# Query product over both x parts, paired output tiles behind attention, and squares gathered on VectorE in a two-layer encoder step

## What was changed

- Query projection: the product of a pair's query weights (high part) with both parts of x is one run of 8 matmuls over 2x194 columns, where it was 16 of 194. The two halves of the bank then have to be added: ScalarE copies the second half to SBUF (`query_low`), VectorE adds the first half to it, and the staging reads the sum.
- Output product of attention: its 8 tiles go to other banks, two pairs of them share one bank; 6 instead of 5 tiles have their first 7 head pairs multiplied ahead of the last one, and one of them moves between the transposes of two items of the last pair.
- Sums of squares: in norm0, norm_v and norm_y the squares of the first 6 or 7 tiles are added on VectorE into `gathered`, and TensorE multiplies the sum with ones once; in norm_u VectorE adds all 8 in one reduction.
- The last norm: ScalarE multiplies x by the gain beside the squares, and VectorE multiplies by the factors in three pieces instead of eight.
- Order: the table of the square root is loaded three tiles before the end of the down product instead of ahead of it; weights of two more up units are split ahead of the root of the norm.

```diff
             pe.wait_ge(proj_staged, q)
         out = psum[:, proj_bank(p, r), :width]
-        for part in range(2):
+        if r == 2:
+            both = psum[:, proj_bank(p, r), :2 * width]
+            for k in range(KT):
+                pe.matmul(both, weights(n, k)[0], gx[:, :, k, cols], start=k == 0, stop=False, skip_group_check=True)
+        for part in range(0 if r == 2 else 2):
             for k in range(KT):
                 pe.matmul(out, weights(n, k)[0], gx[:, part, k, cols], start=part == 0 and k == 0, stop=False)
         for k in range(KT):
-            mm = pe.matmul(out, weights(n, k)[1], gx_b[:, k, cols], start=False, stop=k == KT - 1)
+            mm = pe.matmul(out, weights(n, k)[1], gx_b[:, k, cols], start=False, stop=k == KT - 1,
+                           skip_group_check=r == 2)
         mm.then_inc(unit_used if r else proj_mm, 1)
...
             if r == 1:
                 dve.wait_ge(k_stored, 16 * p)
-        dve.scalar_tensor_tensor(stage[:, r, :n], psum[:, proj_bank(p, r), :n], HD ** -0.5 if r == 2 else 1.0,
+        if r == 2:
+            dve.wait_ge(q_low, p + 1)
+            dve.tensor_tensor(q_sum[:, :], psum[:, proj_bank(p, r), :n], q_sum[:, :], ALU.add).then_inc(q_sum_made, 1)
+            dve.wait_ge(q_sum_made, p + 1)
+        source = q_sum[:, :] if r == 2 else psum[:, proj_bank(p, r), :n]
+        dve.scalar_tensor_tensor(stage[:, r, :n], source, HD ** -0.5 if r == 2 else 1.0,
                                  rs_row[:, start:start + n], ALU.mult, ALU.mult).then_inc(proj_staged, 1)
+    q_low, q_sum_made = sem("q_low"), sem("q_sum_made")
+    def query_low(act, p):
+        act.wait_ge(unit_used, U_KQ + 2 * p + 2)
+        if p:
+            act.wait_ge(proj_staged, 3 * p)
+        act.activation(q_sum[:, :], psum[:, proj_bank(p, 2), NQ:2 * NQ], ACT.Copy).then_inc(q_low, 1)
...
                     mm.then_inc(pv_done, 1)
-    WO_BANKS = (4, 0, 1, 2, 3, 5, 6, 4)
-    WO_EARLY = 5
+    WO_PLACES = ((4, 0), (4, 1), (0, 0), (0, 1), (1, 0), (2, 0), (3, 0), (5, 0))
+    WO_EARLY = 6
     WO_PACE = 2
+    UP_READY = 6
...
         pe.wait_ge(raw_in[raw_slot(n)], 16 * loads_to(n))
         pe.wait_ge(gaps, 1)
-        pe.wait_ge(o_out, pairs[-1] + 1)
+        bank, side = WO_PLACES[d]
         for k in pairs:
-            mm = pe.matmul(psum[:, WO_BANKS[d], :N0], w_raw[raw_slot(n)][:, k * P:(k + 1) * P],
-                           o_full[:, k, :], start=k == 0, stop=k == PAIRS - 1)
+            pe.wait_ge(o_out, k + 1)
+            mm = pe.matmul(psum[:, bank, side * N0:(side + 1) * N0], w_raw[raw_slot(n)][:, k * P:(k + 1) * P],
+                           o_full[:, k, :], start=k == 0 and side == 0, stop=k == PAIRS - 1,
+                           skip_group_check=True)
         return mm
...
     def wo_rest_pe(pe):
         for d in range(KT):
-            if d == KT - 1:
-                pe.wait_ge(wo_out, 1)
             wo_pe(pe, d, range(PAIRS - 1, PAIRS) if d < WO_EARLY else range(PAIRS)).then_inc(unit_used, 1)
-            norm0.sums(pe, {4: (0, 1), 5: (2,), 6: (3, 4), 7: (5,)}.get(d, ()))
+            norm0.sums(pe, {5: (0, 1), 6: (2, 3), 7: (4, 5)}.get(d, ()))
+        pe.wait_ge(wo_out, 4)
...
             if more:
                 proj_pe(pe, p + 1, 1)
+            else:
+                wo_pe(pe, 1, range(PAIRS - 1))
             turn_pe(pe, 4 * p + 1)
...
             else:
                 pe.wait_ge(max_done, ITEMS - 1)
-                wo_pe(pe, 1, range(PAIRS - 1))
+                wo_pe(pe, 2, range(PAIRS - 1))
             weigh_pe(pe, 2 * p)
             turn_pe(pe, 4 * p + 2)
             if not more:
-                wo_pe(pe, 2, range(PAIRS - 1))
+                wo_pe(pe, 4, range(PAIRS - 1))
             turn_pe(pe, 4 * p + 3)
             if not more:
                 pe.wait_ge(max_done, ITEMS)
-                wo_pe(pe, 3, range(PAIRS - 1))
+                wo_pe(pe, 5, range(PAIRS - 1))
         weigh_pe(pe, 2 * PAIRS - 1)
-        wo_pe(pe, 4, range(PAIRS - 1))
+        wo_pe(pe, 3, range(PAIRS - 1))
...
                 splits.up_to(U_KQ + 2 * p + 5)
                 exponentials(act, 4 * p + 2)
+            if more:
+                query_low(act, p + 1)
             exponentials(act, 4 * p + 3)
...
             self.hl, self.b, self.x_ready, self.late = hl, b, x_ready, late
+        gather = 0
         def squares(self, act, d):
...
             if self.at + d >= SQUARES:
                 act.wait_ge(n_sum, self.at + d - SQUARES + 1)
-            act.activation(sq[:, d % SQUARES, :self.n], self.x[:, d, :], ACT.Square).then_inc(n_sq, 1)
+            into = gathered[:, :self.n] if self.gather and d == 0 else sq[:, d % SQUARES, :self.n]
+            act.activation(into, self.x[:, d, :], ACT.Square).then_inc(n_sq, 1)
+        def gather_square(self, dve, d):
+            if 1 <= d < self.gather:
+                dve.wait_ge(n_sq, self.at + d + 1)
+                if d > 1:
+                    dve.wait_ge(n_sum, self.at + d)
+                dve.tensor_tensor(gathered[:, :self.n], gathered[:, :self.n], sq[:, d % SQUARES, :self.n], ALU.add)\
+                    .then_inc(n_sum, 2 if d == 1 else 1)
         def sums(self, pe, tiles=range(KT)):
             for d in tiles:
+                if d < self.gather:
+                    continue
+                if self.gather and d == self.gather:
+                    pe.wait_ge(n_sum, self.at + d)
+                    pe.matmul(psum[:, NORM_BANK, :self.n], ones[:, :], gathered[:, :self.n], start=True, stop=False)
                 pe.wait_ge(n_sq, self.at + d + 1)
...
                 self.late.brief_act(act, d)
-        def act_after(self, act):
+        def act_after(self, act, splits=None, ahead_to=0):
             if self.late:
...
             if self.late:
                 self.late.brief_act(act, KT - 1)
+                splits.up_to(ahead_to)
             self.root(act)
...
             if self.late:
                 self.late.dve_beside(dve, d)
+            if d:
+                self.gather_square(dve, d - 1)
...
             if self.late:
                 self.late.dve_after(dve)
+            self.gather_square(dve, KT - 1)
...
             self.low(dve, KT - 1)
+    own_gathered = sem("own_gathered")
+    class LastNorm(Norm):
+        def act_beside(self, act, d):
+            g = self.gain * KT + d
+            self.squares(act, d)
+            act.activation(normed[:, d, :self.n], self.x[:, d, :], ACT.Copy, scale=gains[:, g:g + 1]).then_inc(y_gain, 1)
+        def act_after(self, act):
+            self.squares(act, KT - 1)
+            g = self.gain * KT + KT - 1
+            act.activation(normed[:, KT - 1, :self.n], self.x[:, KT - 1, :], ACT.Copy, scale=gains[:, g:g + 1])\
+                .then_inc(y_gain, 1)
+            self.root(act)
+        def scale_all(self, dve):
+            for lo, hi in TRIPLES:
+                dve.wait_ge(y_gain, hi)
+                dve.tensor_tensor(normed[:, lo:hi, :self.n], normed[:, lo:hi, :self.n],
+                                  rs[:, None, :self.n].to_broadcast([P, hi - lo, self.n]), ALU.mult).then_inc(y_made, 1)
+    y_gain, y_made = sem("y_gain"), sem("y_made")
     class OwnNorm(LateNorm):
-        def sums(self, pe, tiles=range(KT)):
-            pe.wait_ge(n_sq, self.at + KT)
-            for d in tiles:
-                pe.matmul(psum[:, NORM_BANK, :self.n], ones[:, :], u[:, d, :], start=d == 0, stop=d == KT - 1)\
-                    .then_inc(n_sum, 1)
+        def gather_all(self, dve):
+            dve.wait_ge(n_sq, self.at + KT)
+            dve.tensor_reduce(gathered[:, :self.n], u[:, :, :].rearrange("p d n -> p n d"), mybir.AxisListType.X,
+                              ALU.add).then_inc(own_gathered, 1)
+        def sums(self, pe):
+            pe.wait_ge(own_gathered, 1)
+            pe.matmul(psum[:, NORM_BANK, :self.n], ones[:, :], gathered[:, :self.n], start=True, stop=True)\
+                .then_inc(n_sum, KT)
...
                     act.activation(act_hl[:, j - 3, 0, :m], prod[:, c3 % 2, :m], ACT.Copy).then_inc(act_hi, 1)
                     act.activation(act_b[:, j - 3, :m], prod[:, c3 % 2, :m], ACT.Copy).then_inc(act_bf, 1)
-            sqrt_table(act)
             for d in range(KT):
...
                 if d:
                     norm_out.act_beside(act, d - 1)
+                if d == KT - 3:
+                    sqrt_table(act)
                 splits.up_to(ahead(self.down0 + last_part(d)))
...
         splits.up_to(U_GU + 1)
         for i in range(4):
+            if i == 1:
+                norm_u.gather_all(dve)
             for d in (2 * i, 2 * i + 1):
...
     late1 = LateNorm(3, 3, 1, x1, N1, 3, *late_parts(N1), go_ready)
     norm1 = Norm(3, 4, 1, x1, N1, 3, h1_hl, h1_b, go_ready, late1)
-    norm_y = Norm(4, 0, 2, x1, N1, 4, None, None, lambda e, d: e.wait_ge(down_out, KT + d + 1))
+    norm_y = LastNorm(4, 0, 2, x1, N1, 4, None, None, lambda e, d: e.wait_ge(down_out, KT + d + 1))
```

(28 more changed lines are left out.)

## The program it belongs to

```python
D_MODEL, SEQ, DEC_SEQ, PAST_LEN, CHUNK = 1024, 1024, 32, 256, 64
N_HEADS, PAST_CHUNKS, D_FF = 16, 8, 2816

def rms_norm(x, g):
    return x * rsqrt(mean(x * x, axis=-1) + EPS) * g

def band_attn(h, w_qkv, table, w_o):              # each chunk of 64 sees itself and 8 chunks before
    q, k, v = split(h @ w_qkv, 3)
    s = q_c @ k_c.T * HEAD_DIM ** -0.5 + bias      # a learned, clipped relative bias
    p = softmax(where(valid, s, NEG))
    return (p @ v_c) @ w_o

def gmlp(h, w_in, v_gain, w_s, b_s, w_out):
    u, v = split(gelu(h @ w_in), 2)
    return (u * (mask(w_s) @ rms_norm(v, v_gain) + b_s)) @ w_out

def conv_ffn(h, hist, w_up, conv_w, conv_b, w_down):
    gate, val = split(causal_conv3(h @ w_up, hist) + conv_b, 2)
    return (silu(gate) * val) @ w_down

for i in range(2):
    x = x + mixer[i](rms_norm(x, ln_mix[i]))
    x = x + conv_ffn(rms_norm(x, ln_ffn[i]))
y = rms_norm(x, ln_final)
```

## Where the time went without the edit

| what | value |
|---|---|
| measured time, median (lowest to highest of three) | 614.02 us (604.51 to 617.23) |
| the profiled execution: its own time, its span | 603.05 us, 601.1 us |
| spans of the 8 cores | 594.3 to 601.1 us |
| granted TensorE clock, mean of a core | 0.985 to 0.994 |
| busy share: TensorE, its weight loads, VectorE, ScalarE | 95%, 83%, 73%, 62% |
| HBM read, rate over the span | 113.20 MB, 192 GB/s |
| chain that ended last: TensorE, VectorE, ScalarE, issue, DMA | 71%, 12%, 11%, 3%, 2% |
| attention loop | 79 to 240 us |
| attention's output product and first norm | 240 to 260 us |
| feed-forward 0: up, down | 256 to 372 us, 372 to 413 us |
| gated MLP | 413 to 477 us |
| feed-forward 1: up, down, last norm | 477 to 561 us, 561 to 594 us, 594 to 601 us |
| a product of 8 fp32r matmuls of 392 columns, by the chain of waits | 1.45 us |
| a PSUM tile added on VectorE, 128x194 | 0.35 us |

### One profiled run, no edit

The page is one execution under the profiler, slowest core; times in us unless marked ns, Lnnn a source line. Parts: engine busy times, 40 slices in busy tenths (PEclk is TensorE's granted clock), DMA queues, the critical chain, the costliest instruction groups (busy, mean ns, idle before and its releaser), DMA issues.

```text
span 601.1 us, 11808 instructions; the slowest of 8 cores (594.3 to 601.1 us)
## 1 busy us (share of the span) xinstructions
PE 573.7 (95%) x4436; PEld 496.0 (83%) x4436; DVE 440.9 (73%) x948; ACT 369.7 (62%) x781; POOL 40.0 (7%) x79
## 2 busy tenths in 40 slices
PE   5999999999999999999999998999999999999795
PEld 3565577888888878889999996999987999999694
DVE  5743136887877874589999998852896689998883
ACT  6532145555654644778788777833775788888760
POOL 0330001122221210000000000001000000000000
PEclk9999999999999999999999999899999999999898
DMA  8571332233232344776566665974869989998801
GB/s 236 168 230 54 124 104 80 80 128 114 90 107 86 116 126 151 212 245 211 212 245 247 238 236 182 277 261 144 319 218 307 337 295 309 307 316 263 297 3 37
DMA packets 35112, 115.88 MB, mean 193 GB/s; under 512 B 4688, under 2 KB 5872, under 8 KB 34928
## 3 DMA queue, kind: packets, MB, share of 16 engines
q1 hardware_dynamic: 31168, 102.46, 51.3%
q0 software_dynamic: 3696, 12.52, 7.0%
q10 hardware_dynamic: 192, 0.15, 0.1%
HBM read 113.20 MB, written 1.92 MB: 192 GB/s over the span
## 4 chain that ended last, share of the span: by engine, by line
PE 71%; DVE 12%; ACT 11%; issue 3%; DMA 2%; DVEq 0%; ACTq 0%
PE psum L453 10%; PE psum L852 8%; PE psum L1077 6%; PE psum L1086 6%; PE psum L455 4%; PE psum L856 4%; ACT b_hi L291 4%; PE psum L502 3%; PE psum L503 3%; PE psum L501 3%; DVE b_lo L296 3%; PE psum L645 3%; PE psum L662 3%; PE psum L624 3%; PE psum L1091 3%
## 5 line engine op out<-in xcount | busy, mean ns | idle before, releaser
L296 DVE TENSOR_TENSOR a_lo<-a_raw,a_hi 128x1024 bf16<-128x1024 f32 (+2 forms) x61 | 64.2, 1068 | 53.0 <-ACT a_hi L291 53.0
L291 ACT ACTIVATE a_hi<-a_raw 128x1024 fp32r<-128x1024 f32 (+2 forms) x61 | 56.0, 937 | 40.5 <-PE psum L503 33.3
L296 DVE TENSOR_TENSOR b_lo<-b_raw,b_hi 128x1024 bf16<-128x1024 f32 (+1 forms) x57 | 66.2, 1184 | 3.6 <-ACT b_hi L291 3.4
L453 PE MATMUL psum<-gx,a_hi 128*128 128x384 f32 (+1 forms) x384 | 65.1, 321 | 0.0
L453 PEld LDWEIGHTS psum<-gx,a_hi 128*128 128x128 f32 x384 | 58.9, 189 | 4.2 <-issue 3.3
L291 ACT ACTIVATE b_hi<-b_raw 128x1024 fp32r<-128x1024 f32 (+1 forms) x57 | 57.0, 1031 | 2.6 <-DMA b_raw<-in_w_g 1.8
L1153 ACT ACTIVATE conv_t<-psum,taps 128x194 f32<-128x194 f32 (+1 forms) x88 | 38.2, 484 | 32.2 <-DVE psum L1203 32.2
L1086 PE MATMUL psum<-h_hl,b_hi 128*128 128x392 f32 (+1 forms) x296 | 56.6, 333 | 0.0
L1213 DVE SCALAR_TENSOR_TENSOR conv_t<-psum,taps,conv_t 128x194 f32<-128x194 f32 (+1 forms) x176 | 55.7, 378 | 0.0
L501 PE MATMUL psum<-a_hi,gx 128*128 128x512 f32 x90 | 52.1, 579 | 0.0
L852 PE MATMUL psum<-act_hl,b_hi 128*128 128x388 f32 (+1 forms) x216 | 45.3, 349 | 5.6 <-DVE b_lo L296 4.5
(11 more groups left out here) (205 smaller groups left out, 1192.2 us busy)
## 6 DMA issues: line engine op xcount, KB each, us to landing
b_raw<-in_w_up SPq DMA_DIRECT2D x49, 512.0 KB, 6.9
a_raw<-in_w_up SPq DMA_DIRECT2D x24, 512.0 KB, 7.3
a_raw<-in_w_kq SPq DMA_DIRECT2D x16, 512.0 KB, 3.8
b_raw<-in_w_down SPq DMA_DIRECT2D x16, 512.0 KB, 5.6
extra_raw<-in_w_up SPq DMA_DIRECT2D x15, 512.0 KB, 5.9
b_raw<-in_w_g SPq DMA_DIRECT2D x13, 512.0 KB, 5.3
a_raw<-in_w_down SPq DMA_DIRECT2D x12, 512.0 KB, 5.7
a_raw<-in_w_v SPq DMA_DIRECT2D x16, 256.0 KB, 5.1
```

Source lines behind the costliest of these rows:

```text
L291: act.activation(w_hi[s][:, :width], w_raw[r][:, :width], ACT.Copy).then_inc(hi_made, 1)
L296: engine.tensor_tensor(w_lo[s][:, :width], w_raw[r][:, :width], w_hi[s][:, :width], ALU.subtract)\
L453: pe.matmul(out, weights(n, k)[0], gx[:, part, k, cols], start=part == 0 and k == 0, stop=False)
```

## Measured

Change in run time: -1.1%.

| what | before | after |
|---|---|---|
| median (lowest to highest), four runs each | 609.50 us (604.51 to 617.23) | 598.20 us (598.07 to 598.28) |
| ratio, with its 95% interval | 1 | 0.9892 (0.9868 to 0.9915) |
| spans of the 8 cores, profiled execution | 594.3 to 601.1 us | 590.2 to 596.4 us |
| median of those spans | 597.35 us | 593.1 us |

The changed kernel is 1.1% faster, 6.5 us of 604.7.

What follows compares the result with a forecast made beforehand. Turns of TensorE with VectorE and ScalarE were taken to bound the kernel; terms summed to 9.6 us, taken as 8, giving 595 us from 603.05 or 606 from 614.02; 601 us was put between, range 592 to 609.

Steps and rivals of the forecast that it cites:

- The sums of squares: Down products: six fewer products with ones in the first give 2.0 us, five fewer in the last give 1.2 us.
- The table load: Entry to each down product: 1.28 us on the chain, nothing once behind the first splits; 2.8 us gained in all.
- The output product: Behind attention: moved tile fills a 1.10 us wait, two whole tiles left instead of three; 2.8 us gained, norm0's sums included.
- The query projection: Attention: 0.5 us gained on TensorE becomes a wait for VectorE; seven pairs each end 0.1 to 0.2 us later, 1 us lost.
- norm_u: Norm in the gated MLP: fewer sums on TensorE gain 1 us, since the reduction burdens VectorE.
- The tail: Last norm: eight scalings of 2.26 us become three wide ones of about 1.5 us, 0.8 us gained.

## Review

### Why the time was predicted, and which terms were wrong

The forecast was 601 us, 1.3% faster by its sum; measured were 598.20 us, 1.1% faster (ratio 0.9892, 0.9868 to 0.9915), that is 6.5 us where the prediction took 8. The total held by luck: errors of both signs cancelled. The 601 us also came from a place between two times of the kernel before, 603.05 and 614.02 us. The ratio goes by 604.7 us, and 8 us less than that would have been 597 us. The main cause of the gain lies in the two down products. With those parts alone (later table load, squares of norm_v and norm_y gathered, last norm in three pieces) the kernel took 0.9829 of the time before, 10.3 us less; the rest of the change gives back 4.4 us of it (508.9 for 504.5 us from the first projection to the last reciprocal). These and the stage times below are medians over the cores of one profiled execution, from one start of TensorE to another (the last reciprocal is VectorE's, in the last norm).

**The sums of squares: right in sign, and much too small, since it was the wrong cost.** The prediction counted the matmul time that goes, 2.0 us in the first down product and 1.2 in the last. Gathered squares gave 3.6 and 3.15 us there (142.30 to 138.70 us and 40.00 to 36.85 us, beside the kernel with the later table load only). What they took away was mainly a wait: the first sum stood in TensorE's order ahead of the next tile and waited for ScalarE's square, 1.91 us at the last down product with the later table load alone. On four of eight cores the clock fell behind that wait, and this cost another 1.5 us (40.8 us for the stage, 39.2 us on the four other cores). With the same sums merely one tile later the two stages were 2.0 and 2.6 us shorter. Some 0.6 us of this is matmul time of sums that moved behind the ends of the stages, so about 4 of the 6.75 us are the place of the sum, not its work.

**The table load: 2.8 us gained predicted, 3.7 us measured alone (2.4 to 5.1 by the interval).** Two loads of 1.28 us make 2.6 us and not 2.8; with the 0.20 us of the small instruction behind each load they make 3.0. The stages show 1.5 us at the first entry and 0.75 at the second; the rest isn't seen in them. On core 3 the granted clock behind the first entry was 0.54, the lower level of 1.2 GHz most of the time, after TensorE had stood for 2.14 us, and 1.00 with the load moved behind. The wait, in the timeline of the kernel before, core 3:

```profile
375.59 2.31 PE L852 MATMUL psum<-act_hl,b_hi 128*128 128x388 f32 x6 [2.14 <-DVE b_lo L296]
```

But this clock was not the price: a core of the kernel before whose clock stayed at 1.00 took the same 143.8 us for the stage as five whose clock fell. At the second entry half of the cores gained 1.5 us and half nothing, since the wait for the square, with a fall of the clock behind it, took the place of the wait for the load. The load itself is 1.28 us in the traces; the Trainium skill, page "ScalarE: Activation LUTs", section "What ACT_TABLE_LOAD costs", gives about 1283 ns for every set, and the five loads of this kind on core 0 (1283 ns each) agree.

**The output product: 2.8 us gained predicted, about 1.8 us lost measured.** This step failed, in sign. The prediction let a moved tile fill a wait of 1.10 us, and counted 2.8 of some 5 us of TensorE time as gain, though it said itself that ScalarE sets the pace there. With the output product, norm0 and the splits as before, the last reciprocal started 1.8 us earlier (507.1 for 508.9 us after the first projection); with only the order and the banks as before, and the gathering and the splits of the change kept, 1.7 us earlier (507.2 us). So most of the loss belongs to the order, the banks and the sixth early tile together; single cores lie up to 6 us apart in these starts, and the share of the gathering and the splits is not known better than to about half a microsecond. The tile that moved in between the transposes of the last pair takes 2.3 us in a wait of 1.10 us, so the last pair ends 1.05 us later (163.30 for 162.25 us), and the first addition to x0, with which VectorE's and ScalarE's work on the tiles begins, starts 1.35 us later, since it waits for both tiles of its bank as well. From there on these two engines set the pace, so TensorE gets nothing for its shorter work: on core 3 it was busy 2.28 us of the 6 us from 251 us on, where the kernel before had 5.09, and in the next 6 us it was granted 0.56 of its clock where it had 1.00. All eight cores show the fall (0.50 to 0.78; 0.72 to 1.00 with only the order and the banks as before). A longer wait for the up weights isn't the reason: ScalarE's waits for them are 8.45 us over all cores with the change and 8.17 us with the old order. How the loss divides between the later start and the lower clock was not settled.

**The query projection: 1 us lost predicted, 1.25 us measured** (attention takes 161.00 us before and 162.25 us with the new query product and the order of the output product as before; with the old query product in the changed kernel it is 162.05 for 163.30 us). The mechanism was right: what TensorE gained became a wait, because VectorE's chain to the transposes and the next scores grew by the addition. The gain was smaller than the 0.5 us of the prediction: the 8 matmuls show as 1.70 us and not as 1.45. From the first scores of one pair to those of the next it takes 18.52 us where it took 18.41, and seven of these steps make 0.75 us. The other 0.5 us was not foreseen: ahead of the first pair nothing hides the copy and the addition, and the first scores start 12.8 us behind the first projection where they started 12.3 us behind it. Timeline of the changed kernel, core 0, TensorE's first scores and the projection behind them:

```profile
90.26 1.49 PE L644 MATMUL psum<-keys,q_part 64*128 64x384 f32 x12 [2.10 <-DVE q_part L613]
...
91.68 4.62 PE L459 MATMUL psum<-gx,a_hi 128*128 128x384 f32 x16
```

and two stretches of it (us from:to, length, busy time of TensorE, its weight loads, VectorE, ScalarE and GpSimd, granted clock, DMA share, GB/s):

```profile
85.00:90.00 5.00, 3.15 (x23) 2.43 (x20) 2.00 (x5) 1.40 (x4) 1.07 (x2) 1.00 0.30 118
90.00:96.00 6.00, 5.74 (x28) 5.31 (x28) 4.23 (x11) 2.30 (x4) 1.08 (x2) 0.72 0.06 22
```

The wait is 2.10 us (before: 1.25). On core 0 the clock fell behind it: the 16 matmuls of 384 columns take 4.62 us, and the granted clock of that stretch is 0.72. The seven other cores have the same wait of 2.10 us and keep 1.00, so this fall is no part of the 1.25 us.

**norm_u, the norm of x1 in the gated MLP: 1 us gained predicted, 1.1 us lost measured** (39.4 to 40.5 us from the gated MLP's first product to the mixing product, with the reduction on VectorE against TensorE's eight products). This step failed too, on the price of an instruction that was not in the rows of before. Timeline of the changed kernel, core 3:

```profile
427.81 2.09 DVE L1078 TENSOR_REDUCE gathered<-u 128x136 f32<-128x1088 f32 x1
...
430.05 0.47 PE L1083 MATMUL psum<-gathered,ones 128*128 128x136 f32 x2 [2.51 <-DVE gathered L1078]
```

The reduction reads its 8 tiles crosswise and takes 2.09 us, behind other work of VectorE. TensorE waited 2.51 us for it here and 1.75 to 3.40 us on the other cores; with the 0.47 us of the product that is left this is more than the 2.02 us that its own sums took. The cores spread: without the reduction they took 38.4 to 41.3 us for this stage, with it and the output product as before 40.5 or 40.6 us, so it holds all of them near the time of the slower ones. The Trainium skill, "VectorE: DVE Perf Modes", section "Rules for kernel authors", calls `tensor_reduce` the slowest VectorE op and advises to restructure; the trace agrees, with 1.9 ns for each of its 1,088 elements a partition, where the three multiplications of 408 elements in the last norm took 1.2 ns for each (1.43 us in all).

**The tail: 0.8 us gained predicted, 0.4 us measured.** The scalings went from 2.26 to 1.43 us, but from the last reciprocal's start to the end it is 5.9 and 5.5 us (median over the cores): 0.4 us. From the end of the last multiplication to the end of the span it is 2.6 us before and 3.0 us after, so half of the gain was lost in the output transfers; why was not looked into.

Together, by stages up to the last reciprocal: 5.1 + 3.9 - 1.25 - 1.8 - 1.1 = 4.85 us, beside 4.95 us measured from the first projection to the last reciprocal (513.85 to 508.9 us). With the tail's 0.4 us it is some 5.3 us, beside 4.25 us between the median spans of the two profiled executions, 4.8 us between the times of these executions (603.05 and 598.28 us) and 6.5 us (5 to 8) by the timed runs, which go by the slowest core. What of the rest belongs to the slowest core alone was not settled.

### What to carry to other kernels

Before a small product is priced by its matmul time, look at what it waits for and what stands behind it in TensorE's order: a sum of squares that waits for a ScalarE queue full of weight splits holds the whole engine, and moving it one tile back gave about 4 of the 6.75 us that came of removing most of the sums. Work moved into a wait must be no longer than that wait, and matmul time taken off behind it is worth nothing while VectorE and ScalarE set the pace there: it turns into idle time and a lower granted clock. Small steps added on VectorE ahead of a hand-over cost most at the first pair, where nothing else runs (0.5 us, and 0.11 us at each later pair). And a fall of the clock is only worth chasing where TensorE sets the pace: it cost 1.5 us at the last down product and nothing to be seen on most cores at the first. To tell, compare cores of one execution that have the same wait and a different clock.

### What the runs showed of the hardware

- A halt of TensorE of about 2 us was followed by a lowered granted clock on some cores and not on others, with the same kernel and the same wait. Behind 2.12 to 2.14 us at the first down product of the kernel before it fell on seven cores of eight (0.54 on core 3), behind 2.35 us at the last down product on all eight (0.57 on core 3), behind 1.9 us of waiting for a square with the later table load alone on four of five (0.57 on core 3), but behind 2.10 us at the first scores of the changed kernel on one of eight (0.72 on core 0). The wait of 1.25 us ahead of the first scores of the kernel before left it at 1.00 on all eight. So the length of one wait did not decide it. Where it fell, eight matmuls that take 1.25 us took 2.08 us. The Trainium skill, "TensorE: Matmul & The Clock Gate", section "HAM oscillation — how this bites in real kernels", describes matmuls that start at the halved clock after a wait; the rows of the down products agree, and those of the first scores do not on seven cores of eight.
- A `tensor_reduce` over a crosswise view of 8 tiles, 1,088 fp32 elements a partition, took 2.09 to 2.10 us on every core; an addition over 194 elements took 0.35 us.
